# Tail of a decoder layer on eight cores: a third buffer of scaled rows, the mixer's first two column blocks between the last transposes, and square sums ahead of the narrowing copy

### Which function is being tuned?

```python
mix = concatenate([ret_out, mla_out]) @ w_o               # 1024 -> 1024
h = h + rmsnorm(mix, post_mix_norm)
hn = rmsnorm(h, pre_ffn_norm)
ff = (silu(hn @ w_gate) * (hn @ w_up)) @ w_down           # 1024 -> 2816 -> 1024
h = h + rmsnorm(ff, post_ffn_norm)
e = rmsnorm(p @ w_ple_proj, ple_norm)                     # 256 -> 1024
gate = sigmoid(h @ w_ple_gate + b_ple_gate)
h = h + e * gate                                          # the output
```

### Which lines change?

`HN` gets a third buffer, and TensorE transposes the tile four places back instead of three. Three of the last four transposes move into the mixer: tile 13 behind column block 0, tiles 14 and 15 behind block 1. For this the mixer's block 0 takes PSUM pair 1 and block 1 pair 0, and their waits are shortened to what they read and overwrite. In the last down product VectorE copies the first two transposed tiles of the last part (`turned(0)`, `turned(1)`) ahead of the final scaling rather than behind it. In the last part ScalarE takes the square sum of tile i before it narrows tile i+2, not after.

```diff
--- before.py
+++ after.py
@@ -1150,11 +1150,11 @@
...
-    LOW_K, LOW_Q = m_carry + 11264, o_xs + 14336
+    LOW_K, LOW_Q, HN2 = m_carry + 11264, o_xs + 14336, o_xs + 5504
     o_pr = o_xt0 + 1024
...
     TM = [at_f32(LOW_Q, 1024), at_f32(LOW_Q + 1024, 1024)]
-    HN = [at_bf(o_pr + 2048 + i * 512, 1024) for i in range(2)]
+    HN = [at_bf(o_pr + 2048, 1024), at_bf(o_pr + 2560, 1024), at_bf(HN2, 1024)]
     HT = [at_bf(o_pr + 1024 + i * 512, 1024) for i in range(2)]
...
@@ -1243,9 +1243,9 @@
...
                 rows(i + 3)
-            if i >= 7:
-                turned(i - 3)
-        for i in range(NOWN - 3, NOWN):
+            if i >= 8:
+                turned(i - 4)
+        for i in range(NOWN - 4, NOWN):
             turned(i)
...
@@ -1299,7 +1299,7 @@
...
             for kc in range(8):
-                ins = e.transpose(out=tb[:, kc * 128:(kc + 1) * 128], in_=HN[i % 2][:, kc * 128:(kc + 1) * 128], identity=ident)
+                ins = e.transpose(out=tb[:, kc * 128:(kc + 1) * 128], in_=HN[i % 3][:, kc * 128:(kc + 1) * 128], identity=ident)
             ins.then_inc(p_hT, 1)
...
@@ -1314,10 +1314,9 @@
...
             ins.then_inc(p_mx, 1)
-            if i >= 3:
-                turn_h(i - 3)
-        for i in range(NOWN - 3, NOWN):
-            turn_h(i)
+            if i >= 4:
+                turn_h(i - 4)
+        turn_h(NOWN - 4)
...
@@ -1341,20 +1340,27 @@
...
             if q == 0:
-                e.wait_ge(v_mx, NOWN)
-                e.wait_ge(v_hT, NOWN)
+                e.wait_ge(v_mx, NOWN - 2)
+                e.wait_ge(v_hT, 4)
             else:
...
                 n = q * NFC + fc
+                if n == 1:
+                    e.wait_ge(v_mx, NOWN)
                 if n >= 2:
...
                 for kc in range(8):
-                    e.matmul(banks[2 * (fc % 2)], lhsT=wg3[:, kc, f], rhs=hnq[:, :, kc, :], start=(kc == 0), stop=(kc == 7))
+                    e.matmul(banks[2 * ((fc + 1) % 2)], lhsT=wg3[:, kc, f], rhs=hnq[:, :, kc, :], start=(kc == 0), stop=(kc == 7))
                 for kc in range(8):
-                    ins = e.matmul(banks[2 * (fc % 2) + 1], lhsT=WU[kc][:, f], rhs=hnq[:, :, kc, :], start=(kc == 0), stop=(kc == 7))
+                    ins = e.matmul(banks[2 * ((fc + 1) % 2) + 1], lhsT=WU[kc][:, f], rhs=hnq[:, :, kc, :], start=(kc == 0), stop=(kc == 7))
                 ins.then_inc(p_gu, 1)
+                if n == 0:
+                    turn_h(NOWN - 3)
+                elif n == 1:
+                    turn_h(NOWN - 2)
+                    turn_h(NOWN - 1)
             if q == 0:
...
@@ -1403,9 +1409,9 @@
...
             e.wait_ge(v_rh, j // 2 + 1)
-            if j >= 2:
-                e.wait_ge(p_hT, j - 1)
-            e.activation(out=HN[j % 2], in_=HX[j % 4], func=AF.Copy, scale=st_h(j)[:, 3:4]).then_inc(a_hn, 1)
+            if j >= 3:
+                e.wait_ge(p_hT, j - 2)
+            e.activation(out=HN[j % 3], in_=HX[j % 4], func=AF.Copy, scale=st_h(j)[:, 3:4]).then_inc(a_hn, 1)
...
@@ -1432,7 +1438,7 @@
...
                     e.wait_ge(v_act, n - 1)
-                e.activation(out=SGM[n % 2], in_=banks[2 * (fc % 2)], func=AF.Silu).then_inc(a_sl, 1)
+                e.activation(out=SGM[n % 2], in_=banks[2 * ((fc + 1) % 2)], func=AF.Silu).then_inc(a_sl, 1)
             for b in range(4):
...
@@ -1444,8 +1450,6 @@
...
         for i in range(NOWN):
-            if i + 2 < NOWN:
-                narrow(i + 2)
             e.wait_ge(p_e, i + 1)
...
@@ -1454,6 +1458,8 @@
...
             e.activation(out=junk, in_=pairs[1], func=AF.Square, accum_out=st_e(i)[:, 0:1]).then_inc(a_re, 1)
+            if i + 2 < NOWN:
+                narrow(i + 2)
             e.wait_ge(p_gt, i + 1)
...
@@ -1469,10 +1475,10 @@
...
             cv.mark(e.reciprocal(out=st_h(j)[:, 3:4], in_=st_h(j)[:, 2:3]))
-            if j >= 2:
-                e.wait_ge(p_hT, j - 1)
+            if j >= 3:
+                e.wait_ge(p_hT, j - 2)
             cv.settle()
-            e.tensor_scalar(out=HN[j % 2], in0=HX[j % 4], scalar1=st_h(j)[:, 3:4], scalar2=None, op0=ALU.mult).then_inc(v_hn, 1)
+            e.tensor_scalar(out=HN[j % 3], in0=HX[j % 4], scalar1=st_h(j)[:, 3:4], scalar2=None, op0=ALU.mult).then_inc(v_hn, 1)
...
@@ -1489,17 +1495,24 @@
...
             e.scalar_tensor_tensor(out=TM[i % 2], in0=pairs[i % 3], scalar=st_m(i)[:, 3:4], in1=bc_post, op0=ALU.mult, op1=ALU.mult).then_inc(v_mx, 1)
-            if i >= 3:
-                turned_h(i - 3)
+            if i >= 4:
+                turned_h(i - 4)
             e.wait_ge(d_x3[i % 4], 16 * (i // 4 + 1))
...
                 norm_h(i - 1)
+        norm_h(NOWN - 1)
+        turned_h(NOWN - 4)
         turned_h(NOWN - 3)
-        norm_h(NOWN - 1)
         turned_h(NOWN - 2)
         turned_h(NOWN - 1)
+
+        def turned(i):
+            e.wait_ge(p_h2T, i + 1)
+            if i >= 2:
+                e.wait_ge(p_gt, i - 1)
+            e.tensor_copy(out=H2T[i % 2].rearrange("p k t -> p (k t)"), in_=banks[i % 2].bitcast(BF16)).then_inc(v_h2T, 1)
...
@@ -1509,13 +1522,16 @@
...
                 e.wait_ge(a_sl, n + 1)
-                e.tensor_tensor(out=ACTT[fc], in0=SGM[n % 2], in1=banks[2 * (fc % 2) + 1], op=ALU.mult).then_inc(v_act, 1)
+                e.tensor_tensor(out=ACTT[fc], in0=SGM[n % 2], in1=banks[2 * ((fc + 1) % 2) + 1], op=ALU.mult).then_inc(v_act, 1)
             if q == 0:
...
                 n = 4 * q + b
+                if n == NOWN - 1:
+                    turned(0)
+                    turned(1)
                 e.wait_ge(a_rd, n + 1)
...
@@ -1523,14 +1539,6 @@
...
-        def turned(i):
-            e.wait_ge(p_h2T, i + 1)
-            if i >= 2:
-                e.wait_ge(p_gt, i - 1)
-            e.tensor_copy(out=H2T[i % 2].rearrange("p k t -> p (k t)"), in_=banks[i % 2].bitcast(BF16)).then_inc(v_h2T, 1)
-
-        turned(0)
-        turned(1)
         e.wait_ge(d_m4, 32)
...
             e.wait_ge(g_re, i + 1)
```

### What does the profiler show before the change?

One profiled execution on the slowest core, in us unless ns is written; L12 is line 12 of the kernel. 1 busy time (PEld: TensorE's weight loads), 2 busy tenths in 40 slices (PEclk: granted clock), 3 DMA queues, 4 the chain that ended last, 5 costly groups with the idle time before them and its releaser, 6 DMA issues.

```text
span 1805.8 us, 29771 instructions; the slowest of 8 cores (1791.7 to 1805.8 us)
## 1 busy us (share of the span) xinstructions
PE 1659.2 (92%) x9280; PEld 798.8 (44%) x9280; DVE 916.2 (51%) x1767; ACT 975.7 (54%) x1466; POOL 351.6 (19%) x457
## 2 busy tenths in 40 slices
PE   3899999999779999999999999969999999999897
PEld 1455555555444444445344433434444444444332
DVE  2676777767656556648548324861111111111365
ACT  4544445444468898898898998742111121212343
POOL 2455555555460000000000100001020110201111
PEclk9999999999989999999999999979999999999999
DMA  9754554544120000000000574769020110205443
GB/s 281 191 112 113 117 117 108 119 111 110 26 36 1 1 1 1 1 1 1 1 1 1 87 119 66 248 215 154 24 93 1 70 47 24 93 1 119 139 163 117
DMA packets 39798, 145.85 MB, mean 81 GB/s; under 512 B 4192, under 2 KB 4576, under 8 KB 36448
## 3 DMA queue, kind: packets, MB, share of 16 engines
q1 hardware_dynamic: 28800, 102.99, 17.1%
q0 software_dynamic: 10848, 40.97, 14.3%
HBM read 156.59 MB, written 28.31 MB: 102 GB/s over the span
## 4 chain that ended last, share of the span: by engine, by line
PE 51%; ACT 9%; DVE 4%; issue 4%; DMA 2%; ACTq 0%; POOL 0%; SPq 0%; DVEq 0%; POOLq 0%
PE ps L1354 9%; PE ps L1356 9%; PE ps L1373 8%; PE ps L1025 8%; ACT arena L1051 8%; PE ps L1010 5%; PE ps L1012 5%; PE ps L1386 2%; PE ps L953 1%; PE ps L957 1%; DMA arena<-hs 1%; PE ps L962 1%; PE ps L1315 1%; DVE arena L1120 1%; PE ps L1337 1%
## 5 line engine op out<-in xcount | busy, mean ns | idle before, releaser
L1051 ACT ACTIVATE arena<-ps 128x1024 bf16<-128x1024 f32 (+1 forms) x576 | 532.9, 974 | 73.2 <-PE ps L1010 40.1
L284 PE MATMUL ps<-arena 128*128 128x512 bf16 (+2 forms) x1920 | 387.8, 354 | 33.4 <-ACT arena L416 29.5
L1025 PE MATMUL ps<-arena 128*128 128x512 bf16 (+3 forms) x1280 | 332.9, 349 | 13.0 <-DVE arena L1133 12.8
L284 PEld LDWEIGHTS ps<-arena 128*128 128x128 bf16 x1920 | 182.2, 98 | 189.5 <-issue 42.7
L1512 DVE TENSOR_TENSOR arena<-arena,ps 128x512 bf16<-128x512 f32 x88 | 60.6, 688 | 245.1 <-ACT arena L1435 245.1
L1435 ACT ACTIVATE arena<-ps 128x512 f32<-128x512 f32 x88 | 52.6, 597 | 237.5 <-PE ps L1356 237.5
L1025 PEld LDWEIGHTS ps<-arena 128*128 128x128 bf16 x1280 | 117.0, 97 | 139.6 <-issue 32.9
L1010 PE MATMUL ps<-arena 96*128 96x512 bf16 (+3 forms) x640 | 166.8, 350 | 9.0 <-ACT arena L1051 4.0
L1354 PE MATMUL ps<-arena 128*128 128x512 bf16 x704 | 169.1, 381 | 1.8 <-DVE arena L1482 1.8
L1012 PE MATMUL ps<-arena 128*128 128x512 bf16 (+3 forms) x640 | 164.0, 345 | 6.2 <-ACT arena L1051 3.9
L1356 PE MATMUL ps<-arena 128*128 128x512 bf16 x704 | 168.3, 380 | 0.0
(11 more groups left out here) (201 smaller groups left out, 2136.7 us busy)
## 6 DMA issues: line engine op xcount, KB each, us to landing
arena<-x_all SPq DMA_DIRECT2D x80, 512.0 KB, 4.0
arena<-xt_all POOLq DMA_DIRECT2D x16, 1024.0 KB, 9.6
hs<-arena SPq DMA_DIRECT2D x32, 512.0 KB, 2.7
arena<-hs SPq DMA_DIRECT2D x32, 512.0 KB, 4.0
arena<-w_in SPq DMA_DIRECT2D x8, 1024.0 KB, 15.2
out<-arena SPq DMA_DIRECT2D x16, 512.0 KB, 2.9
arena<-w_gate POOLq DMA_DIRECT2D x8, 704.0 KB, 25.2
arena<-w_up POOLq DMA_DIRECT2D x8, 704.0 KB, 31.3
```

Source lines behind the costliest of these rows:

```text
L284: ins = e.matmul(pbank(c, pos)[:, 0:ncol], lhsT=XT[c % 2][:, kc, slot * 128:(slot + 1) * 128], rhs=w_in3[:, kc, c0:c0 + ncol], start=(kc = ...
L1025: ins = e.matmul(ACC[run(t) % 2][:, 512 - w:512], lhsT=VV[:, blk, 64 * a:64 * a + 128], rhs=pr[:, j, :], start=(first(t) and j == 0), stop ...
L1051: e.activation(out=prob_view(t), in_=score_view(t), func=AF.Exp).then_inc(a_ex, 1)
```

### How fast was the old version?

| | us |
| --- | --- |
| time, median of 3 runs (lowest to highest) | 1806.03 (1800.25 to 1807.2) |
| time of the profiled execution | 1807.63 |
| span of its slowest core, core 5 (all: 1791.7 to 1805.8) | 1805.8 |
| TensorE matmuls busy over the span | 1659.2 (92%) |
| stretch 1134 to 1215 (the first loop): TensorE / VectorE / ScalarE busy | 60.66 / 66.28 / 50.87 |
| stretch 1215 to 1686 (the mixer): the same | 463.81 / 82.27 / 85.84 |
| stretch 1686 to 1806 (the last part): the same | 97.72 / 70.49 / 49.91 |

### What did the forecast say?

Mixer bound by TensorE, first loop paced by VectorE, last part by a chain through the load. Gains of 5, 5 and 15 us sum to 25 at most, taken as 21: 1785 us, between 1775 and 1797.

### What happened to the run time?

Change in run time: -1.2%.

The changed kernel takes 1782.85 us (median of 4 runs, 1782.72 to 1784.4), against 1804.97 us (1800.25 to 1807.2) for the kernel before. The ratio is 0.988, with a 95% interval of 0.9861 to 0.99: 21.7 us less. The eight cores now end between 1775.8 and 1780.8 us; before, between 1791.7 and 1805.8 us.

What follows compares the result with a forecast made beforehand.

Steps and rivals of the forecast that it cites:

- the 4 us: Taken off the 25 us sum, leaving 21 us: places overlap, loads come closer together, other cores may gain less.
- Last part, spacing: Last part's tiles: embeddings every 5.9 us instead of 7.02 us, load staying in the chain; 1.1 us on 14 tiles, 15 us.
- Last part, start: Start of last part: earlier copy removes TensorE's 4.16 us wait and the slow eight matmuls behind it; 5 us.
- Hand-over: First loop to mixer: two column blocks, about 7 us of work, fill TensorE's gap; block 2 must wait, so 5 us.
- The other side: Late load holds transposes, sigmoid queues behind narrowing copy, mixer's block 2 waits as long as was saved; ends at 1808 us.

### Why was the prediction right, and where its terms were not?

The forecast was 1785 us, and the time is 1782.85 us. The total was right, and so was the direction at both places. That the total came so close is in part luck. The forecast added 5 us at the hand-over, 5 us at the start of the last part and 15 us for the spacing of its tiles, and took 4 of the 25 us off again. Measured, the three are worth 9.9, 1.3 to 1.6 and 10.5 us: one was too small, two were too large, and the errors cancelled. Of its grounds for the 4 us one held, that other cores gain less; that the places overlap did not show.

**The main cause.** The change is made of two nearly equal gains that add. In the last part, ScalarE took the square sum of tile i behind a narrowing copy that waited for the load of tile i+2; that load could only start when tile i-2 had been added up. So the loop went over load, copy, square sum, GpSimd, VectorE and embedding (the product of 4 matmuls that makes `e`), three tiles long, and TensorE waited at its end: 7.3 to 10.7 us, depending on the core. With the square sum alone moved ahead of the copy it waited 1.7 to 2.2 us, and the kernel takes 1794.55 us against 1803.97 us (ratio 0.9942, by the ratio 10.5 us). A sixth buffer of rows with the old order, so that the load starts a tile earlier, gives about the same: 1791.94 us (0.9931). At the hand-over, the mixer's first two column blocks fill the time in which TensorE waited for the last scaled rows. The edits of the first loop and the hand-over alone give 1794.09 us (0.9945, 9.9 us). The product of the two single ratios is 0.9887, against 0.988 measured for the whole. The 1.3 us between them are of the size of what the early copies gave, 1.3 to 1.6 us, but the intervals are wider than that.

**Last part, spacing: the old loop was read rightly, the gain oversized.** The forecast took 7.02 us per tile before and 5.9 us after, 15 us in all. After the change the embeddings come every 5.87 to 5.89 us on every core, over the last 14 tiles. But the spacing before was core 5's own: over the same 14 tiles it was 6.93 us there, which makes 14.6 us on this core, and 6.3 us at the median over the cores. The last part, from the last down product to TensorE's last matmul, took 104.9 us at the median and 112.8 us on core 5. The measured term, in the time of the slowest core, is 10.5 us. The timeline of core 1 of the kernel before shows the usual case, and that of core 5 the other one:

```profile
1744.62 1.02 PE L1337 MATMUL ps<-arena 128*128 128x512 bf16 x4 [0.40 <-DVE arena L1539]
1750.80 1.02 PE L1337 MATMUL ps<-arena 128*128 128x512 bf16 x4 [0.40 <-DVE arena L1539]
1756.87 1.02 PE L1337 MATMUL ps<-arena 128*128 128x512 bf16 x4 [0.29 <-DVE arena L1539]
```

```profile
1758.70 1.02 PE L1337 MATMUL ps<-arena 128*128 128x512 bf16 x4
1766.11 1.84 PE L1337 MATMUL ps<-arena 128*128 128x512 bf16 x4 [1.63 <-DVE arena L1539]
1773.40 1.03 PE L1337 MATMUL ps<-arena 128*128 128x512 bf16 x4
1779.27 1.02 PE L1337 MATMUL ps<-arena 128*128 128x512 bf16 x4
1786.60 1.86 PE L1337 MATMUL ps<-arena 128*128 128x512 bf16 x4 [1.56 <-DVE arena L1539]
```

On core 1 each of these tiles waits 0.3 to 0.4 us and the clock stays up. On core 5 the lateness falls on every third tile in one wait of 1.6 us, and the matmuls behind it take 1.84 and 1.86 us where 1.02 us is usual. Core 5 has four such places; each cost 1.5 to 1.7 us in the embedding and the eight matmuls behind it, 6.6 us in all, and it waited 10.7 us at the embedding where core 1 waited 7.3 us. The two together, 10.0 us, are about the 9.8 us by which core 5's last part was longer. What makes a core fall into this pattern was not tested.

The forecast's reason for 5.9 us in place of 5.61 us, that the load stays in the chain, failed, so that number is luck. In the changed kernel ScalarE waits for loads 0.2 us in all on core 5, and no load stands in the chain that ended last there. On core 6 it waits 11.2 us, and the tiles come as often. What stands in that chain are TensorE's own matmuls and, in two tiles, the way from one embedding to the next over the square sum, GpSimd's two small steps and VectorE's scaling. On core 5 every embedding from the fourth on starts 0.15 to 0.2 us after the end of that scaling, by turns 5.64 and 5.84 us after the one before.

**Last part, start: this step failed.** The forecast gave 5 us for VectorE's copying the first two transposed tiles earlier (a wait of 4.16 us and the lower clock behind it). With those copies late and the rest of the change kept, the last part took 97.3 us in place of 96.0 us, so they are worth 1.3 us (1.6 us by the lowest times, 1782.96 against 1781.32 us). The 4.16 us did go, but a wait of 3.59 us came up at the second embedding, and the eight gate matmuls behind it took 3.55 us at the lower clock. That embedding may overwrite its PSUM pair only after the first tile's scaling, which needs a root from GpSimd; the root stands behind a residual addition of 2.34 us on the same engine, and that waits for the last down product. The forecast followed the chain up to the first matmuls and not to the next meeting with the down product.

**Hand-over: right in kind, undersized.** The forecast said 5 us, because block 2 has to wait for VectorE. It does, 3.98 us on core 5 and 3.26 to 3.80 us on the others. But the first two blocks had taken 9.41 us before (1215.01 to 1224.42 on core 5), since they ran at the lower clock in part, and the forecast counted only about 7 us for them. All of that now lies inside the old gap. What is given back is the wait and a block 2 of 3.57 and 3.16 us in place of 1.90 and 1.90. Measured, the stage from the first `w_o` matmul to block 3 takes 90.6 us at the median. It took 100.9 us in the kernel before, and 98.6 and 98.1 us in the two kernels that changed only the last part, so it falls by 7.5 to 10.3 us. Alone it moved the time by 9.9 us.

That VectorE paces the first loop was right, but not by its own work alone. With two buffers in place of three and the interleaving kept, the stage took 91.9 us and the time rose by 2.4 to 3.2 us, so the third buffer is not the larger part. VectorE's last transposed copy ends 83.5 to 84.3 us after the first `w_o` matmul with the change, and 85.3 to 87.6 us in the kernels with the old first loop: it moved by 1 to 4 us, and most of the 7.5 to 10.3 us came from what TensorE does meanwhile. And VectorE itself waits for the stores of transposed rows, whose two buffers (`HT`) it fills. Its waits for them on core 5 around the first loop, before and after, in all, times, longest:

```profile
DVE arena L1482 <- DMA hnd<-arena: 9.3, 4, 3.1
DVE arena L1488 <- DMA hnd<-arena: 7.1, 4, 3.2
```

Over the cores these waits were 5.1 to 10.3 us before and 4.0 to 7.5 us after. The forecast does not name them, and no kernel here gave these rows a further buffer.

**The other side** was the late load holding the transposes in place of the embedding, and block 2 waiting for as long as was saved. The first hardly happened: with the square sum moved alone, ScalarE still waited 15.2 us for loads on core 4 and 13.3 us on core 5, and TensorE's transposes waited for its copies only 0.4 and 0.9 us there, and not at all on the other cores. The second happened in part, with the 3.98 us above.

The Trainium skill, "PSUM — Partial Sum Buffer", section "Engine vs sequencer instructions", says that the queues of ScalarE, VectorE and GpSimd are strict FIFO. The traces agree, in the old loop as in the wait that took the place of the 4.16 us. On core 5 before, an embedding ended at 1738.60, and its square sum stood behind a copy whose load landed at 1740.70. After, the first tile's square sum was done at 1680.38, and GpSimd's two steps of 128x1 on it began at 1683.61, behind the addition of 2.34 us.

### What carries over to other kernels?

In a loop that loads rows, put first on each engine what depends on nothing late, and put the instruction that waits for a load just ahead of the point where its result is needed; a further buffer does the same job where there is room. Before counting a wait at a stage's border as a gain, follow the other engines' queues to the next meeting with the stage before: here 5 us shrank to 1.3 to 1.6 us. And read a spacing from several cores, as the slowest core of one execution can show a pattern that the others don't have.

### What did the runs show of the hardware?

A wait of TensorE can be paid twice, and its length alone does not tell whether it is. In the last part of the kernel before, waits of 1.56 to 2.71 us at the embedding on core 5, and one of 1.78 us on core 6, were followed by four matmuls of 1.76 to 1.86 us. Waits of 1.75 and 2.08 us on core 7, and one of 2.18 us on core 6, left them at 1.02 us. Core 6 and core 7:

```profile
1727.00 1.86 PE L1337 MATMUL ps<-arena 128*128 128x512 bf16 x4 [1.78 <-DVE arena L1539]
```

```profile
1733.65 1.02 PE L1337 MATMUL ps<-arena 128*128 128x512 bf16 x4 [2.08 <-DVE arena L1539]
```

In the rows of 1.02 us a matmul starts every 0.22 us, and the granted clock there is 1.00 of 2.4 GHz; in those of 1.86 us one starts every 0.42 us, and it is 0.50, so 1.2 GHz. Core 5, with four such places, had the longest last part before, 112.8 us; core 6, with one, had 107.8 us, and the other six, with none, 103.0 to 105.8 us. After the change, where the waits behind the second embedding are under 1 us, all eight lie between 95.7 and 96.0 us.

The Trainium skill, "TensorE: Matmul & The Clock Gate", sections "What's actually happening" and "HAM oscillation — how this bites in real kernels", tells of two clock levels and of waits between bursts of matmuls that bring the lower one back each time. The traces agree on the two levels: in the changed kernel, behind a wait of 3.36 us and eight transposes, the eight gate matmuls of block 0 start every 0.42 us ((1202.25 - 1198.87) / 8), and those of the next row every 0.22 us ((1203.99 - 1202.25) / 8). That a wait brings the lower level back each time does not hold for the short waits above.

With the loads gone as the limit, by the square sum moved or by a sixth buffer of rows, the tiles come every 5.8 to 5.9 us, a little above the 5.61 us seen between two tiles without a wait. The trace of the changed kernel shows what stands in the rest. From its chain on core 5, start, length, what:

```profile
1747.61 1.13 POOL arena L1577
1748.87 0.56 POOL arena L1579
1749.60 1.29 DVE arena L1547
1751.03 1.02 PE ps L1336 x4
```

And the same first step of GpSimd in the kernel before, where its line is 1569:

```profile
1743.05 0.20 POOL arena L1569
```

GpSimd's first step on 128x1 numbers takes 0.20 us here. In the changed kernel it takes 0.7 to 1.1 us, and it meets VectorE's last addition of a tile (two operands of 128x1024 f32, 1.23 us). On cores 3 and 5, from the third tile on, the step began in every tile while that addition ran and ended 0.04 to 0.05 us after it, here at 1748.73 after 1748.68. That the addition holds the step up is read from these times; no kernel here moved the one away from the other.
